# One pass of squares for two norms, with the plain sum moved to GpSimd and VectorE's order changed

### What does this kernel compute?

```python
def rmsnorm(x, g, eps=RMS_EPS):
    xf = x.astype(jnp.float32)
    y = xf * lax.rsqrt(jnp.mean(xf * xf, axis=-1, keepdims=True) + eps)
    return (y * g.astype(jnp.float32)).astype(x.dtype)

# end of the first block
h = rmsnorm(x, norm_ple[i])
x = x + jax.nn.sigmoid(h @ w_ple_gate[i]) * (p[i] @ w_ple_proj[i])
return rmsnorm(x, norm_final)

# start of the second block (x is what the first returned, xc the context)
h = _modulate(_rmsnorm(x, norm1_g), sh1, sc1)
hc = _modulate(_rmsnorm(xc, norm1_g), csh1, csc1)
rq, rk, rv, rg, aq, ak, av = jnp.split(h @ w_in, SPLIT_IDX, axis=-1)
```

### What was edited?

The second pass of squares in `SecondIn` (eight on ScalarE, seven additions on VectorE) is taken out. In its place GpSimd adds the squares that `Ple` makes anyway, except the last, and two accumulating matmuls ahead of job 2 of `SecondIn` (instead of one ahead of job 15) sum over the channels; the scale that follows and its use come nine jobs earlier. In `Ple`, `late` is taken out, so VectorE's weight splits precede its gating for every job; each tile's weighted sum directly follows its add, instead of the next tile's gate product; the context is scaled two tiles at a time in tiles 0 to 3 and split two at a time in tiles 1 to 4; and the table load for the logarithm is ahead of the last square, behind the last sigmoid.

```diff
--- before.py
+++ after.py
@@ -2598,15 +2598,12 @@
 class Ple(Stage):
 
 
-    CONTEXT_SCALE = [(0, 1, 2), (3,), (4,), (5,), (6,), (7,), (), ()]
-    CONTEXT_SPLIT = [(), (0, 1), (2,), (3,), (4,), (5,), (6, 7), ()]
-
     def __init__(self, pr, x, moving, of, modulation, p_raw, p_hi, p_lo, sig, context, acc2):
         self.pr, self.x, self.of, self.modulation, self.context = pr, x, of, modulation, context
         self.p_raw, self.p_hi, self.p_lo, self.sig, self.acc2 = p_raw, p_hi, p_lo, sig, acc2
         self.jobs = [Job(pr.taken + n, moving if n % 2 == 0 else split_parts(p_hi, p_lo, 2)) for n in range(2 * KT)]
-        (self.p_in, self.p_hi_made, self.p_lo_made, self.gate, self.sigmoid, self.mul, self.added, self.sq, self.acc2_made) = (
-            pr.sem("ple_" + k) for k in ("in", "hi", "lo", "gate", "sig", "mul", "add", "sq", "acc2"))
+        (self.p_in, self.p_hi_made, self.p_lo_made, self.gate, self.sigmoid, self.mul, self.added, self.sq, self.acc1_made,
+         self.acc2_made) = (pr.sem("ple_" + k) for k in ("in", "hi", "lo", "gate", "sig", "mul", "add", "sq", "acc1", "acc2"))
 
     def load(self, pool):
         pool.dma_start(self.p_raw[:, :, :], self.pr.dram["p"].rearrange("(k p) t -> p k t", p=P)).then_inc(self.p_in, 16)
@@ -2639,18 +2636,20 @@
         if j == 0:
             act.wait_ge(self.gate, tile + 1)
             nc.scalar.activation(self.sig[:, tile % 2, :], self.sig[:, tile % 2, :], ACT.Sigmoid).then_inc(self.sigmoid, 1)
-            for k in self.CONTEXT_SPLIT[tile]:
-                self.context.act_hi(act, k)
+            if tile == KT - 1:
+                nc.scalar.preload_act_table(ACT.Ln)
         else:
+            if 1 <= tile <= 4:
+                for k in range(2 * tile - 2, 2 * tile):
+                    self.context.act_hi(act, k)
             act.wait_ge(self.added, tile + 1)
             if tile == 0:
                 act.wait_ge(pr.sum_added, (KT - 2) * pr.sum_uses)
                 act.wait_ge(pr.sum_done, pr.sum_uses)
             elif tile >= 2:
+                act.wait_ge(self.acc1_made, max(1, tile - 2))
                 act.wait_ge(self.acc2_made, tile - 1)
             nc.scalar.activation(pr.sum_sq[:, tile % 2, :], self.x[:, tile, :], ACT.Square).then_inc(self.sq, 1)
-            if tile == KT - 1:
-                nc.scalar.preload_act_table(ACT.Ln)
 
     def dve(self, dve, n, bank, done):
         pr, nc, x, sig = self.pr, self.pr.nc, self.x, self.sig
@@ -2668,32 +2667,33 @@
             if tile >= 2:
                 dve.wait_ge(self.added, tile - 1)
             nc.vector.tensor_tensor(sig[:, tile % 2, :], bank, pr.rstd[:, 0, :], ALU.mult).then_inc(self.gate, 1)
-            if tile:
-                self.weigh(dve, tile - 1)
-            for k in self.CONTEXT_SPLIT[tile]:
-                self.context.dve_lo(dve, k)
         else:
             dve.wait_ge(self.sigmoid, tile + 1)
             nc.vector.tensor_tensor(sig[:, tile % 2, :], bank, sig[:, tile % 2, :], ALU.mult).then_inc(self.mul, 1)
             dve.wait_ge(self.mul, tile + 1)
             nc.vector.tensor_tensor(x[:, tile, :], x[:, tile, :], sig[:, tile % 2, :], ALU.add).then_inc(self.added, 1)
-            for k in self.CONTEXT_SCALE[tile]:
-                self.context.dve_y(dve, k)
-            if tile == KT - 1:
-                self.weigh(dve, tile)
-
-    def weigh(self, dve, tile):
+            dve.wait_ge(self.sq, tile + 1)
+            if tile == 0:
+                nc.vector.tensor_scalar(self.acc2[:, :], pr.sum_sq[:, 0, :], pr.gains[:, 4, 0:1], None, ALU.mult).then_inc(self.acc2_made, 1)
+            else:
+                dve.wait_ge(self.acc2_made, tile)
+                nc.vector.scalar_tensor_tensor(self.acc2[:, :], pr.sum_sq[:, tile % 2, :], pr.gains[:, 4, tile:tile + 1], self.acc2[:, :],
+                                               ALU.mult, ALU.add).then_inc(self.acc2_made, 1)
+            if 1 <= tile <= 4:
+                for k in range(2 * tile - 2, 2 * tile):
+                    self.context.dve_lo(dve, k)
+            if tile < 4:
+                for k in range(2 * tile, 2 * tile + 2):
+                    self.context.dve_y(dve, k)
+
+    def pool(self, pool):
         pr, nc = self.pr, self.pr.nc
-        dve.wait_ge(self.sq, tile + 1)
-        if tile == 0:
-            nc.vector.tensor_scalar(self.acc2[:, :], pr.sum_sq[:, 0, :], pr.gains[:, 4, 0:1], None, ALU.mult).then_inc(self.acc2_made, 1)
-        else:
-            dve.wait_ge(self.acc2_made, tile)
-            nc.vector.scalar_tensor_tensor(self.acc2[:, :], pr.sum_sq[:, tile % 2, :], pr.gains[:, 4, tile:tile + 1], self.acc2[:, :],
-                                           ALU.mult, ALU.add).then_inc(self.acc2_made, 1)
-
-    def late(self, n):
-        return n % 2 == 1
+        for k in range(1, KT - 1):
+            pool.wait_ge(self.sq, k + 1)
+            if k > 1:
+                pool.wait_ge(self.acc1_made, k - 1)
+            one = pr.sum_sq[:, 0, :] if k == 1 else pr.sum_acc[:, :]
+            nc.gpsimd.tensor_tensor(pr.sum_acc[:, :], one, pr.sum_sq[:, k % 2, :], ALU.add).then_inc(self.acc1_made, 1)
 
 
 class SecondIn(Stage):
@@ -2701,7 +2701,6 @@
 
 
     FIRST = 3
-    SQUARES, FACTOR = 6, 15
 
     def __init__(self, pr, x, ple, context, y, a_hi, a_lo, factor, dests, ctx_dests, tiles, scales, decays):
         self.decays = decays
@@ -2715,9 +2714,8 @@
         self.order, self.dests, self.ctx_dests, self.scales = order, dests, ctx_dests, scales
         base = pr.taken
         self.jobs = [Job(base + tiles.index(n), con if c else lat, TC if c else T) for n, c in order]
-        (self.out, self.summed, self.log, self.made, self.y_made, self.hi, self.lo, self.sq, self.sq_added, self.rms, self.rms_log,
-         self.rms_made, self.scaled) = (pr.sem("in2_" + k) for k in (
-             "out", "sum", "log", "made", "y", "hi", "lo", "sq", "sq_acc", "rms", "rms_log", "rms_made", "scaled"))
+        (self.out, self.summed, self.log, self.made, self.y_made, self.hi, self.lo, self.rms, self.rms_log, self.rms_made, self.scaled) = (
+            pr.sem("in2_" + k) for k in ("out", "sum", "log", "made", "y", "hi", "lo", "rms", "rms_log", "rms_made", "scaled"))
 
     def batches(self):
         f = self.FIRST
@@ -2730,9 +2728,11 @@
         if n == 1:
             pe.wait_ge(self.ple.acc2_made, KT)
             nc.tensor.matmul(pr.bank[7], pr.c["ones"], self.ple.acc2[:, :], start=True, stop=True).then_inc(self.summed, 1)
-        if n == self.FACTOR:
-            pe.wait_ge(self.sq_added, KT - 1)
-            nc.tensor.matmul(pr.bank[6], pr.c["ones"], pr.sum_acc[:, :], start=True, stop=True).then_inc(self.rms, 1)
+        if n == 2:
+            pe.wait_ge(self.ple.acc1_made, KT - 2)
+            nc.tensor.matmul(pr.bank[6], pr.c["ones"], pr.sum_acc[:, :], start=True, stop=False)
+            pe.wait_ge(self.ple.sq, KT)
+            nc.tensor.matmul(pr.bank[6], pr.c["ones"], pr.sum_sq[:, 1, :], start=False, stop=True).then_inc(self.rms, 1)
 
     def ready(self, pe, n, k):
         if n == self.FIRST:
@@ -2752,14 +2752,7 @@
         for k in {1: range(0, 2), 2: range(2, 4), 3: range(4, KT)}.get(n, ()):
             act.wait_ge(self.y_made, k + 1)
             nc.scalar.activation(self.a_hi[:, k, :], self.y[:, k % 4, :], ACT.Identity, bias=pr.mod[:, 0, k:k + 1]).then_inc(self.hi, 1)
-        k = n - self.SQUARES
-        if 0 <= k < KT:
-            if k < 2:
-                act.wait_ge(self.ple.acc2_made, KT - 1 + k)
-            else:
-                act.wait_ge(self.sq_added, max(1, k - 2))
-            nc.scalar.activation(pr.sum_sq[:, k % 2, :], self.x[:, k, :], ACT.Square).then_inc(self.sq, 1)
-        if n == self.FACTOR:
+        if n == 2 * self.FIRST:
             act.wait_ge(self.rms, 1)
             nc.scalar.activation(self.factor[:, 1, :], pr.bank[6], ACT.Ln, scale=1.0 / D, bias=pr.eps(0)).then_inc(self.rms_log, 1)
             act.wait_ge(self.rms_log, 1)
@@ -2784,14 +2777,7 @@
                     dve.wait_ge(self.hi, k)
                     nc.vector.scalar_tensor_tensor(self.a_lo[:, k - 1, :], self.y[:, (k - 1) % 4, :], pr.mod[:, 0, k - 1:k],
                                                    self.a_hi[:, k - 1, :].bitcast(F32), ALU.add, ALU.subtract).then_inc(self.lo, 1)
-        k = n - self.SQUARES
-        if 1 <= k < KT:
-            dve.wait_ge(self.sq, k + 1)
-            if k > 1:
-                dve.wait_ge(self.sq_added, k - 1)
-            one = pr.sum_sq[:, 0, :] if k == 1 else pr.sum_acc[:, :]
-            nc.vector.tensor_tensor(pr.sum_acc[:, :], one, pr.sum_sq[:, k % 2, :], ALU.add).then_inc(self.sq_added, 1)
-        k = n - self.FACTOR - 1
+        k = n - 2 * self.FIRST - 1
         if 0 <= k < KT:
             dve.wait_ge(self.rms_made, 1)
             nc.vector.scalar_tensor_tensor(self.x[:, k, :], self.x[:, k, :], pr.param("norm_final")(k), self.factor[:, 1, :],

```

### What did one profiled run look like?

One profiled execution on the slowest core, in us unless ns is written; L12 is line 12 of the kernel. 1 busy time (PEld: TensorE's weight loads), 2 busy tenths in 40 slices (PEclk: granted clock), 3 DMA queues, 4 the chain that ended last, 5 costly groups with the idle time before them and its releaser, 6 DMA issues. The chain is left out here.

```text
span 1786.0 us, 29746 instructions
## 1 busy us (share of the span) xinstructions
PE 1713.9 (96%) x12672; PEld 1348.1 (75%) x12672; DVE 1048.6 (59%) x1468; ACT 709.8 (40%) x1059; POOL 105.1 (6%) x126
## 2 busy tenths in 40 slices
PE   7999999999999999999999999998898899999997
PEld 5666768888876888888888788873476678888885
DVE  6757586667537657667665762327784544343433
ACT  4344544424226343232324554235663334232322
POOL 2000000000000110001112000003100100000001
PEclk9999999999999999999999999999999999999998
DMA  5112221010035344436563222230001222222321
GB/s 210 60 59 77 95 85 38 26 50 24 28 134 186 118 154 153 165 128 238 178 222 112 75 86 83 83 110 0 1 1 60 71 89 100 94 99 90 106 95 47
DMA packets 49076, 171.15 MB, mean 96 GB/s; under 512 B 5537, under 2 KB 6945, under 8 KB 48177
## 3 DMA queue, kind: packets, MB, share of 16 engines
q1 hardware_dynamic: 39184, 133.00, 21.2%
q0 software_dynamic: 9760, 36.25, 5.9%
HBM read 160.84 MB, written 8.39 MB: 95 GB/s over the span
## 5 line engine op out<-in xcount | busy, mean ns | idle before, releaser
L367 PE MATMUL pair<-h_hi,w_hi 128*128 128x512 f32 x1032 | 416.9, 404 | 25.9 <-DVE h_lo L765 12.4
L369 PE MATMUL pair<-h_hi,w_lo 128*128 128x512 f32 x1032 | 405.0, 392 | 0.0
L368 PE MATMUL pair<-h_lo,w_hi 128*128 128x512 f32 x1032 | 405.0, 392 | 0.0
L408 DVE TENSOR_TENSOR w_lo<-w_raw,w_hi 128x1024 fp32r<-128x1024 f32 (+2 forms) x225 | 265.9, 1184 | 189.1 <-ACT w_hi L390 188.9
L390 ACT CAST w_hi<-w_raw 128x1024 fp32r<-128x1024 f32 (+2 forms) x225 | 221.9, 989 | 224.7 <-PE pair L369 220.9
L367 PEld LDWEIGHTS pair<-h_hi,w_hi 128*128 128x128 f32 x1032 | 195.9, 190 | 83.4 <-issue 22.1
L368 PEld LDWEIGHTS pair<-h_lo,w_hi 128*128 128x128 f32 x1032 | 196.0, 190 | 42.6 <-issue 4.1
L369 PEld LDWEIGHTS pair<-h_hi,w_lo 128*128 128x128 f32 x1032 | 195.5, 189 | 42.0
L367 PE MATMUL pair<-ff_f_hi,w_hi 128*128 128x512 f32 x512 | 199.7, 390 | 0.6 <-issue 0.6
L369 PE MATMUL pair<-ff_f_hi,w_lo 128*128 128x512 f32 x512 | 199.2, 389 | 0.0
L368 PE MATMUL pair<-ff_f_lo,w_hi 128*128 128x512 f32 x512 | 199.2, 389 | 0.0
(11 more groups left out here) (417 smaller groups left out, 2510.1 us busy)
## 6 DMA issues: line engine op xcount, KB each, us to landing
w_raw<-in_w_ff SPq DMA_DIRECT2D x128, 512.0 KB, 3.2
mod_w<-in_w_mod POOLq DMA_DIRECT2D x48, 512.0 KB, 3.6
w_raw<-in_w_in SPq DMA_DIRECT2D x22, 512.0 KB, 3.2
w_raw<-in_w_gate SPq DMA_DIRECT2D x16, 512.0 KB, 3.3
w_raw<-in_w_out SPq DMA_DIRECT2D x16, 512.0 KB, 3.2
w_raw<-in_w_rwkv SPq DMA_DIRECT2D x15, 512.0 KB, 3.2
w_raw<-in_w_da SPq DMA_DIRECT2D x12, 512.0 KB, 4.2
w_raw<-in_w_ple_gate SPq DMA_DIRECT2D x8, 512.0 KB, 3.2
```

What stands on the lines that cost most here:

```text
L367: nc.tensor.matmul(out, w_hi, x_hi, start=(k == 0), stop=False)
L368: nc.tensor.matmul(out, w_hi, x_lo, start=False, stop=False)
L369: last = nc.tensor.matmul(out, w_lo, x_hi, start=False, stop=(k == kt - 1))
L408: nc.vector.tensor_tensor(lo[:, s % SPLIT_SLOTS, 0:cols], pr.raw[:, w % RAW_SLOTS, 0:cols], hi[:, s % SPLIT_SLOTS, 0:cols].bitcast(F32), A ...
```

### What were the times without the change?

| what | value |
|---|---|
| median of 3 runs | 1789.26 us (1788.03 to 1789.57) |
| profiled execution | 1788.03 us |
| span of its trace | 1786.0 us, mean granted TensorE clock 0.991 |
| TensorE busy | 1713.9 us (96%) |
| VectorE busy | 1048.6 us (59%) |
| ScalarE busy | 709.8 us (40%) |
| GpSimd busy | 105.1 us (6%) |

### What happened to the run time?

The kernel now needs 0.83% more time.

The kernel after took 1803.6 us as the median (1801.77 to 1805.23), beside 1789.08 us before in the same comparison: 1.0083 times as long, with a 95% interval of 1.007 to 1.0095. The forecast was 1796.5 us with a range to 1800 us: the direction is right, but the loss of 14.5 us is twice the 7.3 us forecast, and the time lies outside the range.

The account below looks back on a forecast made before the run. The prediction took TensorE to bound this part, with VectorE's loop becoming slower than it in three tiles. Loop 3, last tile 3.3 and extra matmul 1.0 summed to 7.3 us more: 1796.5 us, range 1791.5 to 1800.

Parts of the forecast that it names:

- The order at the last tile: End of the gated stage: table load, cast and split precede the last weighted sum; TensorE waits about 3.3 us longer.
- The loop without contention: VectorE's gated-stage loop grows from 6.37 to about 7.6 us in three tiles; costs about 3 us with 0.92 back.
- the first tile's stall: Gated stage, first tile: TensorE stalls near 1.7 us, counted within the loop's cost of about 3 us.
- The weighted sum in that loop: VectorE's gated-stage loop: sum and its scaling wait put at 0.66 and 0.70 us; GpSimd's adds end in time.
- The squares and the matmuls: Input projection: removing squares beside a busy TensorE buys nothing; a second matmul for the plain sum adds 1.0 us.

### Why was the prediction right in direction and wrong in size?

**The main cause of the measured loss** of 14.5 us is the new order of VectorE's and ScalarE's work in the gated stage (`Ple`). With all of that order put back, and GpSimd's adds, the removed squares and the earlier matmuls kept, the kernel took 1790.1 us, the same as before (1.0003 times, 0.9994 to 1.0013). The order costs in three ways; their sizes are read from the traces. The largest two are nearly equal, and together they are most of the loss.

- The collision, 5.7 us: VectorE's weighted sum now stands in the loop that feeds TensorE, at the moment when GpSimd adds the same squares. Both engines have two operands in SBUF, and VectorE's operation then takes 1.88 us instead of 0.75, in six of the eight tiles. With GpSimd's adds cut to eight columns and nothing else altered, the sum took 0.79 us and the kernel 1797.6 us, about 6 us less.
- The order at the last tile, 5.9 us: TensorE waits 3.4 us longer for the last weighted sum, and its matmuls behind that wait run at half clock for 2.5 us more. With the order of that tile alone put back the kernel took 1797.8 us.
- The longer loop itself, without collision: 2.8 us.

The extra matmul adds 0.85 us. What the forecast lacked is the collision and the half clock, 8.2 us together.

**The loop without contention: right.** VectorE's loop runs from the gate product of one tile to that of the next. The prediction lengthened it from 6.37 to about 7.6 us in three tiles, over the 6.85 us that TensorE needs for a tile, and asked about 3 us for it, a stall of 1.7 us at the first tile included. With the adds made narrow the loop measured 7.57 us, the first tile's stall 1.67 us, and the gated stage took 2.82 us more than before.

**The weighted sum in that loop: the step that failed.** The prediction put 0.66 us into the loop for the sum, read from a stretch of the trace in which no add of GpSimd stood beside it, and judged GpSimd's adds only by whether they end in time. They do, at 1.29 us each, but they delay VectorE. In the changed kernel the loop measured 8.65 us, and the gated stage 7.5 us more than before instead of 3; the delay also pushes back the last tile's sum by about 1 us (TensorE waited 4.5 us for it, and 3.6 with narrow adds). With each add moved behind the weighted sum the time stayed at 1803.7 us, since the context splits (1.91 us instead of 0.87) or the weight split (2.26 instead of 1.21) then paid. The trace of the kernel before held a sign of it: in the stage ahead, one weight split began while GpSimd was still adding and took 1.52 us, another began after the add had ended and took 1.22. Plainer still, a small split of 128x256 that began 0.25 us behind an add took 1.36 us, where such a split took 0.42 us at 1012.90. Here they are, VectorE's and then GpSimd's rows of before:

```profile
960.16 1.52 DVE L408 TENSOR_TENSOR w_lo<-w_raw,w_hi 128x1024 fp32r<-128x1024 f32 x1 [0.71 <-ACT w_hi L390]
972.39 1.22 DVE L408 TENSOR_TENSOR w_lo<-w_raw,w_hi 128x1024 fp32r<-128x1024 f32 x1 [1.65 <-ACT w_hi L390]
981.69 1.36 DVE L408 TENSOR_TENSOR w_lo<-w_raw,w_hi 128x256 fp32r<-128x256 f32 x1
1012.90 0.42 DVE L408 TENSOR_TENSOR w_lo<-w_raw,w_hi 128x256 fp32r<-128x256 f32 x1
...
959.27 1.33 POOL L778 TENSOR_TENSOR norm_pair<-norm_pair,norm_sq 128x512 f32<-128x512 f32 x1 [4.06 <-ACT norm_sq L760]
970.56 1.34 POOL L778 TENSOR_TENSOR norm_pair<-norm_pair,norm_sq 128x512 f32<-128x512 f32 x1 [4.10 <-ACT norm_sq L760]
981.44 1.33 POOL L778 TENSOR_TENSOR norm_pair<-norm_pair,norm_sq 128x512 f32<-128x512 f32 x1 [4.10 <-ACT norm_sq L760]
```

The Trainium skill, SBUF — State Buffer, section "Who interferes with whom", has the rule: "A DVE instruction with two SBUF inputs contends with a GpSimd instruction that reads SBUF". The traces agree, for the weighted sum (0.75 to 1.88 us), the pair of context splits (0.87 to 1.91 us) and the weight split (1.21 to 2.26 us). At the price measured here, 1.88 less 0.75 us, the loop in the prediction would have had about 1.1 us more per tile.

**The order at the last tile: right in the wait, wrong in its price.** The prediction saw that the table load, the cast and the split now stand ahead of the last weighted sum, and put the sum, and with it TensorE's wait, 3.3 us later. From VectorE's last gate product to the sum it was 6.97 us (1052.34 to 1059.31), beside 3.58 before (1042.44 to 1046.02), so 3.4 us later; with the order of the last tile put back it was 3.56 us again. What was missing is what the wait does to TensorE's clock. Behind 4.51 us of idle time the granted clock was 0.50 until about 1066 us, and the matmul that waits for the sum took, with the job behind it, 6.57 us instead of 4.11. With the order put back, the wait was 1.08 us, the clock stayed at 1.00, and 2.46 us came back. With the narrow adds the clock still fell, behind 3.59 us; that this kernel's 1797.6 us lie close to the forecast of 1796.5 us is therefore partly luck, since the forecast had no term for the clock.

**The squares and the matmuls: right.** The prediction gave nothing for the removed second pass of squares and 1.0 us for a second matmul. Behind job 2 of `SecondIn`, where that pass stood, TensorE's trace is shorter by 0.86 us alone, and that is the single matmul that stood there. The two matmuls that replace it added 1.71 us ahead of job 2, which leaves 0.85 us.

The traces' sum: loop 2.8, collision 4.7 in the gated stage and 1.0 at the last sum, order at the last tile 3.4, clock 2.5, matmuls 0.85, together 15.2 us. So much do the two traces differ from the matmul that sums the context's squares, ahead of the gated stage, to the end. No run takes out the collision and the last tile's order together and leaves the longer loop; that these parts add up is read from the stretches.

### What carries over to other kernels?

Before an operation is moved to GpSimd, look at what VectorE runs at the moment that releases it. Here one square released both, they collided in all six tiles, and VectorE paid 1.13 us for an add of 1.29 us. Place such an add where VectorE waits for another engine: with the order of the kernel before, 0.9 us of the add fell into such a wait, and the operation behind it paid 0.27 us. Moving it just one operation later gained nothing. And when a wait of TensorE grows to several microseconds, look at the granted clock behind it and count the slow matmuls into the price of the wait; here they added 2.5 us to 3.4 us of waiting.

### What did the runs show of the hardware?

A VectorE operation on 128x512 with two operands in SBUF took 1.88 us beside a GpSimd add of 1.29 us, and 0.75 us alone. VectorE's record began 0.04 us ahead of GpSimd's, and yet it was VectorE that was held up; the add kept its 1.29 us. Where the add began 0.17 us behind the first of two context splits, the add took 1.47 us, and the pair of splits still 1.04 us more than alone. TensorE's granted clock fell to 0.50 behind idle times of 4.51 and 3.59 us, for about 6 us after the longer one, and stayed at 1.00 behind one of 1.08 us.
